# Products of constants into an unread bank, at eight places where TensorE waits between stages

## The chip, the cores and the metric

The kernel runs on one core of a Trainium2 chip. The metric is the device time of one execution in microseconds (us), the median over repeated runs. A second source is one profiled execution, whose trace records each engine's instructions and the clock that was granted to TensorE. That clock has two levels here, 1.2 and 2.4 GHz, shown as 0.50 and 1.00.

## The reference

A two-layer encoder trunk on 1024 tokens of width 1024, all in float32. What matters of it:

```python
for l in range(DEPTH):                      # 2 layers
    proj = _rms_norm(x, norm1_g[l]) @ w_in[l]             # 1024 -> 2144 columns
    dq, dk, dv, cq, ckv, kr, pu = jnp.split(proj, IN_SPLITS, axis=-1)
    # differential attention: 4 heads, two softmaxes each, ALiBi bias, q and k normalised
    # latent attention: q and kv from low-rank latents, a rotary part, 4 heads
    # pooling: centred windows 2, 4, 8, 16
    x = x + jnp.concatenate([o_diff, o_mla, o_pool], axis=-1) @ w_out[l]
    x = x + _hier_moe(_rms_norm(x, norm2_g[l]), ...)      # top group of 4, then 2 of its 8 experts
```

`_hier_moe` finds two experts for each token, gathers the tokens of an expert, runs a gated feed-forward block of 256 hidden columns on them, and adds the weighted rows back.

## The kernel before

The five engines run programs of their own, joined by semaphores; the order of work on each is the order in which its program is written. Tokens are worked in 8 tiles of 128. Each layer has three stages:

- `phase1`, per tile: TensorE transposes the normalised tile (`turn_x`), projects it with `w_in` (`project_first` for the first tile, `project` after it), transposes q and k (`turn_maps`), does the pooling and latent pieces (`turn_rest`), the small up-projections (`up_q`, `up_kv`) and the transposes of the latent heads (`turn_mla`). VectorE normalises in between.
- `phase2`, per tile: for 8 units u, TensorE transposes the probabilities (`turn_probs`), computes the scores of unit u+2 and the product with the values. In the first tile, at u = 2, it also does the `turn_mla` left over from `phase1`. Then comes the output projection, and for the tile before the router product (`route_tile`).
- `phase3`: TensorE ranks the tokens per expert (`rank_tokens`), computes the slots of each pass (`slot_ids`), transposes gathered rows (`turn_rows`), and runs the experts.

A call of `barrier` stands between `phase2` and `phase3`, and another at the layer's end. On each engine it drains the engine, counts `phase_done` up by one, and waits until all five have done so.

PSUM has eight banks of 512 float32 columns. `PA` and `PB` take transposes; each is free for TensorE once ScalarE (`ta_free`) or VectorE (`tb_free`) has copied it out. The tensor `PS` has the other six: scores in banks 0 to 3, values and outputs in 4 and 5. `evacuated(ta)` and `evacuated(tb)` are waits for the latest copy out of `PA` and `PB`. `ident` is the 128x128 identity, and `cst` the tile of constants that holds it, loaded once at the start.

The order of VectorE's program counts at one place. In the first tile of `phase2` it does, in this order: copy `PB` of u = 1, `mix(2)`, two `bias_scores`, `norm_mla` (which raises `mla_normed`), and only then the copy of `PB` for u = 2.

A float32 product appears as two MATMUL records in the trace, and as one in the lists of instructions.

Of the kernel before, what the change touches and what calls it, by code (L numbers as in the profile page):

```python
# [37 lines left out]
HALF = 512  # L38
# [306 lines left out]
def program(nc, x, w_in, w_uq, w_ukv, pool_w, w_out, w_router, w_gate, w_up, w_down,  # L345
# [8 lines left out]
    with ctx, nc.allow_low_precision(reason="whole numbers below 2**24 become indices"):  # L354
# [6 lines left out]
        cst = sb("cst", [P, N_K])  # L361
# [108 lines left out]
        PS = ctx.enter_context(nc.psum_tensor("PS", [P, 6 * HALF], F32))  # L470
# [24 lines left out]
        ident = cst[:, K_ID:K_ID + P]  # L495
# [180 lines left out]
        def _(pe):  # L676
            n = Counts("pe")
# [17 lines left out]
            def evacuated(c, later=0):  # L695

                pe.wait_ge(c.sem, c.value(c.k + 1 - later))


            def turn_x():  # L700
                pe.wait_ge(s.xn_ready, xn.next())
                for c, bank, full, k0 in ((ta, PA, s.ta_full, 0), (tb, PB, s.tb_full, 4)):
                    pe.wait_ge(c.sem, c.next())
                    for k in range(4):
                        t = pe.transpose(bank[:, k * P:(k + 1) * P], xn1[:, (k0 + k) * P:(k0 + k + 1) * P], ident)
                    t.then_inc(full, 1)
# [20 lines left out]
            def turn_maps():  # L727

                pe.wait_ge(s.pj_normed, pjn.next())
                for c, bank, full, c0 in ((ta, PA, s.ta_full, 0), (tb, PB, s.tb_full, HALF)):  # L730
                    pe.wait_ge(c.sem, c.next())
                    for h in range(DH):
                        t = pe.transpose(bank[:, h * P:(h + 1) * P], pj[:, c0 + h * P:c0 + (h + 1) * P], ident)
                    t.then_inc(full, 1)
# [32 lines left out]
            def up_kv():  # L767
                pe.wait_ge(s.tb_free, tb.next())
                pe.matmul(PB[:, :], latT[:, 2, :], wukv[:, :], start=True, stop=True).then_inc(s.tb_full, 1)  # L769

            def turn_mla():
                pe.wait_ge(s.mla_normed, mln.next())
                for c, bank, full, src in ((ta, PA, s.ta_full, qc), (tb, PB, s.tb_full, kc)):
                    pe.wait_ge(c.sem, c.next())
                    for h in range(MH):
                        t = pe.transpose(bank[0:MQ, h * P:(h + 1) * P], src[:, h, :], ident)
                    t.then_inc(full, 1)

            def phase1():
                turn_x()  # L780
                evacuated(ta)
                evacuated(tb)
                project_first()
                pe.wait_ge(s.weights_loaded, wtl.next(4))
                turn_x()
                evacuated(ta)
                evacuated(tb)

                def body(odd, last, first=False):
                    project(0, odd)  # L790
                    turn_maps()
                    project(4, odd)
                    turn_rest(first)
                    project(3, odd)
                    up_q()
                    project(1, odd)
                    up_kv()
                    if not last:
                        turn_x()
                    project(2, odd)  # L800
                    turn_mla()
                pe.wait_ge(s.band_ready, 1)
                body(1, False, True)
                body(0, False)
                steady(pe)
                with n.loop(pe, "p1", 1, NT // 2 - 1):
                    body(1, False)
                    body(0, False)
                body(1, True)
                turn_maps()  # L810
                turn_rest(last=True)
                pe.wait_ge(s.proj_kept, kept.next(5))
# [95 lines left out]
            def phase2():  # L908
                def body(i, odd, first, last):
                    q, q_next = qs[odd], qs[1 - odd]  # L910
                    for u in range(8):
                        turn_probs(u)
                        if u == 2 and first:
                            evacuated(ta)
                            evacuated(tb)
                            turn_mla()
                            values_diff(2, True, 1)
                            evacuated(ta)
                            evacuated(tb)
                        if u <= 5:  # L920
                            scores(q, u + 2)
                        if u == 1 and not first:
                            turn_updated(1)
                        if u == 6:
                            pe.wait_ge(s.od_kept, odk.next())
                            if not first:
                                route_tile()
                        if u == 7:
                            if not last:
                                pe.wait_ge(s.q_loaded, ql.next())  # L930
                                scores(q_next, 0, 12)
                            pe.wait_ge(s.od_ready, odr.next())
                            turn_diff()
                        if u < DH:
                            if not (first and u == 2):
                                values_diff(u, first, int(u == 1 and not first))
                        if u in (5, 7):
                            values_mla(u // 2 - 2, first, int(u == 7))
                    mix_pool(i)
                    if first:  # L940
                        pe.wait_ge(s.wo_loaded, wol.next())
                        pe.wait_ge(s.wr_scaled, wrs.next())
                    else:
                        pe.wait_ge(s.logits_kept, lgk.next())
                    project_out(0)
                    if not last:
                        scores(q_next, 1, 12)
                    project_out(1)
                    biased.next(8)
                    expd.next(12)  # L950

                pe.wait_ge(s.q_loaded, ql.next())
                scores(qs[0], 0)
                up_q()
                scores(qs[0], 1)
                up_kv()
                body(0, 0, True, False)
                with n.loop(pe, "p2", 0, NT // 2 - 1) as j:
                    body(j * 2 + 1, 1, False, False)
                    body(j * 2 + 2, 0, False, False)  # L960
                body(T, 1, False, True)
                turn_updated(2)
                xup.next(2)
                evacuated(ta)
                evacuated(tb)
                route_tile()
                lgk.next()


            def rank_tokens():  # L970
                pe.wait_ge(s.mask_ready, masks.next())
                for i in range(NT):
                    for j in range(i + 1):
                        pe.matmul(PS[:, i * NE:(i + 1) * NE], tri[:, :] if j == i else ones[:, :], mb[:, j, :],
                                  start=(j == 0), stop=(j == i))
                for j in range(NT):
                    t = pe.matmul(PS[:, NT * NE:(NT + 1) * NE], ones[:, :], mb[:, j, :],
                                  start=(j == 0), stop=(j == NT - 1))
                t.then_inc(s.rank_full, 1)
# [51 lines left out]

            def phase3():
                rank_tokens()
                slot_ids(0, 0, 0, True)
                slot_ids(0, 1, 1)
                turn_rows(0)
                slot_ids(0, 2, 0)
                turn_rows(1)

                def body(j, first, last):  # L1040
                    for p in range(6):
                        t, g, r = p % 3, p // 3, p % 2
                        gate_up(t, g, r, int(not (last and p == 5)))
                        if not (first and p == 0):
                            down((t + 2) % 3, (p + 5) % 6 // 3)
                        if not (last and p >= 3):
                            slot_ids(j * 2 + (g + 1), t, 1 - r)
                        turn_hidden()
                        if not (last and p >= 4):
                            turn_rows(r)  # L1050
                body(0, True, False)
                with n.loop(pe, "p3", 1, NPASS // 6 - 1) as j:
                    body(j, False, False)
                body(NPASS // 6 - 1, False, True)
                down(2, 1)
                idr.next()
# [1189 lines left out]
```

## Time and profile before

| | us |
|---|---|
| median of 3 runs | 2203.16 (2203.15 to 2203.23) |
| the profiled execution's own time | 2202.58 |
| its span in the trace | 2200.8 |
| TensorE busy in it | 2001.4 (91%) |
| VectorE / ScalarE / GpSimd busy | 1102.1 / 543.5 / 226.2 |
| mean granted TensorE clock | 0.965 |

The profiled execution is the one the durations come from. Its own time is 0.58 us below the median of the runs. The span runs from the first to the last instruction; the remaining 1.8 us lie around it.

### The profile page before, as it was taken

How to read it: one execution, taken by the hardware profiler on the slowest of the kernel's cores; microseconds unless marked ns; L12 is line 12 of the kernel's file. 1: busy time of each engine (PE TensorE's matmuls, PEld its weight loads, DVE VectorE, ACT ScalarE, POOL GpSimd, SP SyncE). 2: the span in 40 equal slices, each digit the busy share in tenths (PEclk: the TensorE clock that was granted, in tenths of full speed). 3: DMA queues.
4: the chain of work that ended last, by engine and by line, in shares of the span. 5: the costliest groups of instructions: out<-in, count | busy, mean ns of one | idle time of the engine just before them, and what ended most of it. 6: DMA issues, size and time to landing. Idle time of an engine off the chain costs nothing.

```text
span 2200.8 us, 35090 instructions
## 1 busy us (share of the span) xinstructions
PE 2001.4 (91%) x12392; PEld 1063.3 (48%) x12392; DVE 1102.1 (50%) x2291; ACT 543.5 (25%) x1010; POOL 226.2 (10%) x311
## 2 busy tenths in 40 slices
PE   5999988999999779999699999799999996999992
PEld 3555545666666533333155555456666663333330
DVE  3545556666666442323135554666666664323224
ACT  0212123343444211111111111334444441111110
POOL 0000001111111111111000000011111111112110
PEclk9999999999999989999899999899999997999996
DMA  6011031311121479999721210332111116999986
GB/s 246 39 38 56 21 134 49 116 58 57 65 68 48 178 293 403 383 405 393 290 98 73 91 62 19 125 125 76 58 57 57 57 56 261 361 396 396 390 342 265
DMA packets 90488, 368.97 MB, mean 168 GB/s; under 512 B 14208, under 2 KB 15488, under 8 KB 71936
## 3 DMA queue, kind: packets, MB, share of 16 engines
q1 hardware_dynamic: 71936, 312.47, 37.2%
q0 software_dynamic: 13824, 33.58, 3.9%
q10 hardware_dynamic: 4608, 21.37, 2.4%
q8 instruction: 70, 1.15, 0.2%
q14 instruction: 50, 0.41, 0.1%
HBM read 321.23 MB, written 62.91 MB: 175 GB/s over the span
## 4 chain that ended last, share of the span: by engine, by line
PE 70%; issue 11%; DMA 8%; DVE 8%; ACT 1%; POOL 1%; SPq 0%; DVEq 0%; POOLq 0%; ACTq 0%
PE PS L712 17%; PE PS L1006 11%; PE PS L904 9%; DMA work<-h_dram,work 6%; PE PS L1022 6%; PE PS L832 5%; PE PS L854 3%; PE PS L722 3%; PE PS L835 3%; PE PS L867 2%; PE PB L845 2%; PE PA L845 1%; DVE work L1512 1%; DMA qreg<-y_dram 1%; PE PA L995 1%
## 5 line engine op out<-in xcount | busy, mean ns | idle before, releaser
L1006 PE MATMUL PS<-wreg,work 128*32 128x512 f32 x1920 | 284.5, 596 | 0.0
L1307 DVE COPY work<-PB 128x512 f32<-128x512 f32 (+1 forms) x232 | 157.2, 678 | 245.5 <-PE PB L769 103.1
L712 PE MATMUL PS<-wreg 128*128 128x512 f32 (+2 forms) x640 | 237.9, 525 | 1.8 <-ACT wreg L1098 1.8
L904 PE MATMUL PS<-wreg,work 128*128 128x512 f32 x512 | 227.5, 598 | 0.7
L1006 PE MATMUL PS<-qreg,work 128*32 128x512 f32 x1152 | 227.7, 597 | 0.0
L1512 DVE CUSTOM_DVE_ANT_0 work<-PS,wreg 128x1024 f32<-128x1024 f32 x128 | 152.5, 1220 | 94.5 <-PE PS L832 94.3
L1167 ACT ACTIVATE work<-work,mn 128x1024 f32<-128x1024 f32 x128 | 146.8, 1148 | 183.7 <-DVE mn L1512 181.8
L712 PE MATMUL PS<-wreg,work 128*128 128x512 f32 (+2 forms) x480 | 178.3, 524 | 0.0
L712 PEld LDWEIGHTS PS<-wreg 128*128 128x128 f32 x640 | 118.6, 190 | 102.7 <-issue 88.0
L1006 PEld LDWEIGHTS PS<-wreg,work 128*32 128x32 f32 x1920 | 75.4, 110 | 174.1 <-issue 169.4
L1735 DVE TENSOR_TENSOR work<-work,PS 128x256 f32<-128x256 f32 x48 | 20.2, 421 | 269.9 <-ACT work L1241 269.9
L904 PEld LDWEIGHTS PS<-wreg,work 128*128 128x128 f32 x512 | 94.8, 190 | 122.1 <-issue 118.7
L1022 PE MATMUL PS<-wreg,work 128*32 128x512 f32 x960 | 144.4, 592 | 0.0
L854 PEld LDWEIGHTS PS<-qreg,work 128*128 128x128 f32 x1024 | 123.8, 196 | 42.2 <-issue 37.5
L854 PE MATMUL PS<-qreg,work 128*128 128x128 f32 x1024 | 131.7, 283 | 7.0 <-ACT work L1176 7.0
L712 PEld LDWEIGHTS PS<-wreg,work 128*128 128x128 f32 x480 | 88.8, 190 | 74.6 <-issue 63.5
L1022 PE MATMUL PS<-qreg,work 128*32 128x512 f32 x576 | 115.4, 592 | 1.6 <-DVE work L1741 1.6
L1829 POOL TENSOR_TENSOR st<-st,cst 128x1 f32<-128x1 f32 x32 | 17.5, 547 | 882.6 <-DVE st L1372 488.0
L1171 ACT ACTIVATE work<-PS,mn 128x1024 f32<-128x1024 f32 x64 | 71.4, 1115 | 144.8 <-DVE mn L1515 144.8
L1241 ACT ACTIVATE work<-PS 128x256 f32<-128x256 f32 x48 | 18.4, 384 | 330.5 <-PE PS L1006 330.5
L1176 ACT COPY work<-PA 128x512 f32<-128x512 f32 x144 | 83.1, 577 | 62.7 <-PE PA L845 40.3
L1714 DVE COPY work<-PS 128x512 f32<-128x512 f32 x48 | 33.2, 692 | 126.9 <-PE PS L1022 126.9
(213 smaller groups left out, 2777.9 us busy)
## 6 DMA issues: line engine op xcount, KB each, us to landing
wreg<-in_w_gate SPq DMA_DIRECT2D x40, 1024.0 KB, 7.8
wreg<-in_w_up SPq DMA_DIRECT2D x40, 1024.0 KB, 11.4
wreg<-in_w_down SPq DMA_DIRECT2D x40, 1024.0 KB, 12.8
qreg<-in_w_gate SPq DMA_DIRECT2D x24, 1024.0 KB, 6.5
qreg<-in_w_up SPq DMA_DIRECT2D x24, 1024.0 KB, 9.0
qreg<-in_w_down SPq DMA_DIRECT2D x24, 1024.0 KB, 13.3
out<-work SPq DMA_DIRECT2D x32, 512.0 KB, 2.7
wreg<-in_alibi SPq DMA_DIRECT2D x16, 1024.0 KB, 5.5
```

What stands on the lines that cost most here:

```text
L712: t = pe.matmul(PS[:, c * HALF:c * HALF + w], hT1[odd][:, k, :], win[:, k, c0:c0 + w], start=(k == 0), stop=(k == KD - 1))
L722: t = pe.matmul(PS[:, c * HALF:c * HALF + w], hT1[0][:, k, :], win[:, k, c0:c0 + w], start=(k == 0), stop=(k == KD - 1))
L832: t = pe.matmul(S[m % 2][:, ks], q[r, u * P:(u + 1) * P], kT[r, u, ks], start=True, stop=True)
L854: t = pe.matmul(OD[:, u, :], AT[0][:, k, :], V[:, k, u * DV:(u + 1) * DV], start=(k == 0), stop=(k == NT - 1))
L904: t = pe.matmul(OUT[half], catT[:, k, :], wo[:, k, half * HALF:(half + 1) * HALF], start=(k == 0), stop=(k == 5))
L1006: m = pe.matmul(GU[rows, :].rearrange("p (m n) -> p m n", m=2), gT[r][:, k, rows], gate_up_of(home(expert_in(t, b), g))[:, :, k, :], start ...
L1022: m = pe.matmul(DN[rows, ns], hT[:, f, rows], down_of(home(expert_in(t, b), g))[:, f, ns], start=(f == 0), stop=(f == 1))
L1167: act.activation(E[:, m % 4, :], SC[:, m % 2, :], ACT.Exp, scale=-1.0, bias=mn[:, m:m + 1], accum_out=rs[:, m:m + 1]).then_inc(s.exp_done, 1)
L1171: act.activation(E[:, m % 4, :], S[m % 2], ACT.Exp, bias=mn[:, m:m + 1], accum_out=rs[:, m:m + 1]).then_inc(s.exp_done, 1)
L1176: act.copy(dst[:, 0:4, :], PA[:, :].rearrange("p (k t) -> p k t", k=4)).then_inc(s.ta_free, 1)
L1307: t = dve.tensor_copy(dst, src)
L1512: dve.tensor_tensor_reduce(SC[:, m % 2, :], S[m % 2], bias[:, u, :], 1.0, 3.0e38, ALU.add, ALU.min, mn[:, m:m + 1]).then_inc(s.biased, 1)
```

## The change

A helper `fill(n)` issues n products of the identity with the first 512 columns of the constants, 128x512 in float32, into bank 5 of `PS` (bank 3 at one place). Nothing reads the result and no semaphore is raised. It is called at eight places in each layer, always with the same count.

```diff
+            def fill(n, bank=5):
+                for _ in range(n):
+                    pe.matmul(PS[:, bank * HALF:(bank + 1) * HALF], ident, cst[:, 0:HALF], start=True, stop=True)
...
             def phase1():
+                fill(18)
                 turn_x()
+                fill(1)
                 evacuated(ta)
                 evacuated(tb)
                 project_first()
...
                 body(1, True)
+                fill(6)
                 turn_maps()
                 turn_rest(last=True)
...
                         if u == 2 and first:
                             evacuated(ta)
                             evacuated(tb)
+                            fill(4)
                             turn_mla()
                             values_diff(2, True, 1)
...
                 up_kv()
+                fill(3)
                 body(0, 0, True, False)
...
                 route_tile()
                 lgk.next()
+                fill(10)
...
             def phase3():
                 rank_tokens()
+                fill(2)
                 slot_ids(0, 0, 0, True)
                 slot_ids(0, 1, 1)
+                fill(5, 3)
                 turn_rows(0)
```

TensorE at the start of the first tile's `phase1`, in the kernel before (`PA`, `PB`: the transposes of `turn_x`):

```order
1 L1059 UNCONDITIONAL_BRANCH [waits consts_loaded]
2 L1059 ISA
3 L703 ISA [waits xn_ready]
4 L705 MATMUL PA<-cst,work 128x128 [waits ta_free]
5 L705 MATMUL PA<-cst,work 128x128 x3
```

and in the changed kernel:

```order
1 L1071 UNCONDITIONAL_BRANCH [waits consts_loaded]
2 L702 MATMUL PS<-cst 128x512 x18
3 L705 ISA
4 L707 ISA [waits xn_ready]
5 L709 MATMUL PA<-cst,work 128x128 [waits ta_free]
6 L709 MATMUL PA<-cst,work 128x128 x3
```

The 18 products stand behind the wait for the constants and ahead of the wait for the normalised tile.

TensorE in the first tile of `phase2` at u = 2, before (L854 is the product with the values of u = 1, L845 `turn_probs`, L776 `turn_mla`):

```order
333 L854 MATMUL PS<-qreg,work 128x128 x7
334 L845 MATMUL PB<-cst,work 128x128 [waits tb_free,mixed]
335 L845 MATMUL PB<-cst,work 128x128 x3
336 L845 MATMUL PA<-cst,work 128x128 [waits ta_free]
337 L845 MATMUL PA<-cst,work 128x128 x3
338 L697 REGISTER_ALU
339 L697 REGISTER_ALU [waits ta_free]
340 L776 MATMUL PA<-cst,work 96x128 [waits ta_free,mla_normed,tb_free]
341 L776 MATMUL PA<-cst,work 96x128 x3
```

and after:

```order
340 L852 MATMUL PA<-cst,work 128x128 [waits ta_free]
341 L852 MATMUL PA<-cst,work 128x128 x3
342 L697 REGISTER_ALU
343 L697 REGISTER_ALU [waits ta_free]
344 L702 MATMUL PS<-cst 128x512 [waits tb_free]
345 L702 MATMUL PS<-cst 128x512 x3
346 L780 MATMUL PA<-cst,work 96x128 [waits ta_free,mla_normed]
347 L780 MATMUL PA<-cst,work 96x128 x3
```

The wait for `tb_free`, which `turn_mla` had, now stands ahead of the four products.

TensorE at the end of `phase2`, before (L882 is `route_tile`, L542 the barrier, L974 `rank_tokens`):

```order
775 L697 REGISTER_ALU
776 L882 MATMUL PS<-wr,work 128x36 [waits tb_free,ta_free]
777 L882 MATMUL PS<-wr,work 128x36 x7
778 L542 ISA
779 L974 MATMUL PS<-work,tri 128x32 [waits phase_done,mask_ready]
```

and after:

```order
782 L889 MATMUL PS<-wr,work 128x36 [waits tb_free,ta_free]
783 L889 MATMUL PS<-wr,work 128x36 x7
784 L702 MATMUL PS<-cst 128x512 x10
785 L542 ISA
786 L984 MATMUL PS<-work,tri 128x32 [waits phase_done,mask_ready]
```

The ten products stand ahead of the barrier.

## Rows read from the trace of the kernel before

**Rows 1.** The page: the granted clock in 40 equal slices, in tenths
```profile
PEclk9999999999999989999899999899999997999996
```
**Rows 2.** Stretches: length, busy us (instructions) per engine, granted clock, DMA share, GB/s
```profile
314.80:323.40 8.60, 7.76 (x35) 4.59 (x35) 1.21 (x2) 2.84 (x5) 0.00 (x0) 0.50 1.03 412
763.20:772.40 9.20, 0.00 (x0) 0.00 (x0) 6.39 (x27) 0.44 (x2) 0.00 (x0) 0.53 0.77 301
1101.70:1108.50 6.80, 5.76 (x14) 3.75 (x15) 3.29 (x12) 0.79 (x2) 0.00 (x0) 0.50 0.63 205
```
**Rows 3.** Timeline, start of both layers: start, us, engine line op, [idle before <-releaser]
```profile
4.70 0.17 DVE L1803 MEMSET ones<- 128x128 bf16 x1
22.74 1.11 PE L705 MATMUL PA<-cst,work 128*128 128x128 f32 x4 [22.74 <-DVE work L1375]
...
1101.77 1.11 PE L705 MATMUL PA<-cst,work 128*128 128x128 f32 x4 [21.64 <-DVE work L1375]
```
**Rows 4.** Chain of waits at both starts: start, us, engine and line
```profile
25.72 31.10 PE PS L722 x80
...
1089.61 0.01 SPq L539
```
**Rows 5.** Timeline, TensorE from phase1 to phase2 in layer 0, and at full clock
```profile
300.47 7.03 PE L712 MATMUL PS<-wreg 128*128 128x512 f32 x16
...
314.80 1.11 PE L733 MATMUL PA<-cst,work 128*128 128x128 f32 x4 [6.42 <-DVE work L1419]
315.70 1.06 PE L733 MATMUL PB<-cst,work 128*128 128x128 f32 x4
...
344.25 0.60 PE L845 MATMUL PB<-cst,work 128*128 128x128 f32 x4
```
**Rows 6.** Chain of waits, the same stretch
```profile
317.60 1.46 PE PB L752 x16
...
319.89 3.69 PE PS L832 x8
```
**Rows 7.** Timeline, start of phase2's first tile
```profile
332.08 0.66 PE L845 MATMUL PB<-cst,work 128*128 128x128 f32 x4 [2.83 <-DVE work L1527]
333.10 3.29 PE L832 MATMUL PS<-qreg,wreg 64*128 64x512 f32 x8
336.58 1.23 DVE L1512 CUSTOM_DVE_ANT_0 work<-PS,wreg 128x1024 f32<-128x1024 f32 x1 [1.42 <-PE PS L832]
339.52 1.99 PE L832 MATMUL PS<-qreg,wreg 64*128 64x512 f32 x8
```
**Rows 8.** Timeline, u = 2 of that tile
```profile
348.72 0.68 DVE L1307 COPY work<-PB 128x512 f32<-128x512 f32 x1
349.46 1.09 PE L776 MATMUL PA<-cst,work 128*96 128x128 f32 x4 [4.17 <-DVE work L1307]
...
356.31 1.22 DVE L1515 TENSOR_REDUCE mn<-PS 128x1 f32<-128x1024 f32 x1 [2.42 <-PE PS L835]
```
**Rows 9.** Timeline, the barrier behind phase2 in both layers
```profile
761.20 1.95 PE L882 MATMUL PS<-wr,work 128*128 128x36 f32 x16 [1.00 <-DVE work L1307]
765.46 0.19 DVE L1638 TENSOR_REDUCE work<-logits 128x8 f32<-128x32 f32 x1 [2.03 <-SPq L539]
...
1837.77 2.53 PE L882 MATMUL PS<-wr,work 128*128 128x36 f32 x16 [1.01 <-DVE work L1307]
1842.03 0.19 DVE L1638 TENSOR_REDUCE work<-logits 128x8 f32<-128x32 f32 x1 [1.44 <-SPq L539]
```
**Rows 10.** Timeline, start of phase3 in layer 0
```profile
776.13 0.38 PE L986 MATMUL PS<-work 128*128 128x4 bf16 x8 [2.28 <-DVE work L1694]
777.19 0.35 DVE L1702 TENSOR_REDUCE work<-PS 96x1 f32<-96x2 f32 x2
...
783.43 1.12 PE L995 MATMUL PA<-cst,work 128*128 128x128 f32 x4 [5.02 <-DMA work<-h_dram,work]
787.33 7.20 PE L1006 MATMUL PS<-wreg,work 128*32 128x512 f32 x64
```

## The prediction

> **What bounds the kernel now.** I read the page first, then stretches of one microsecond around the dips of the clock, then the timeline and the chain of waits at those places, and last the lists of instructions. The page's clock row [rows 1] shows full clock nearly everywhere. The dips stand at the start, where `phase1` turns into `phase2`, at the start of `phase3`, and at the same three places in layer 2. There TensorE works at 1.2 GHz after a wait: from 314.8 to 323.4 us it is busy 7.76 of 8.60 us at a granted clock of 0.50 [rows 2]. Elsewhere TensorE is nearly always busy and the chain runs through it, so what such a place gains or loses is carried to the end. I take each of the eight calls alone and ask three things: is TensorE really idle there, what releases it, and who waits for TensorE.
>
> **Price of one product.** L712 runs 16 records of the same shape in 7.03 us at full clock, 0.43 us each with the last one's tail taken off [rows 5]. A product is two records: 0.86 us at full clock, 1.71 at half. How long the clock stays low once dense work begins is not shown for these products. The nearest rows bound it from both sides. L832 from 333.10 took 3.29 us against 1.99 at full clock, so a low stretch cost 1.3 us there [rows 7]. The 6.8 us at 0.50 from 1101.7 [rows 2] cost at most 3.4. For a batch that starts low I add 2.1 us, nearer the dense case, and keep 1.3 and 3.4 for the range.
>
> **fill(18), fill(1) at the start.** Before, the transposes of `turn_x` start at 22.74 (layer 1) and 1101.77 (layer 2), both with 1.11 us for four records, which is half speed: the same group takes 0.60 at full clock [rows 3, 5]. The eight transposes lose 0.87 us (as in rows 5, 314.80 to 316.76 against about 1.1), and the 80 records of L722 take 31.1 us [rows 4] where 2144 columns times 16, or 67 shares of 512, would take 28.7 at 0.43, so 2.4 more. A warm start gains 3.2 us. In layer 1 TensorE waits only for the constants, which are complete once `ones` is written at 4.87 [rows 3]. The products run from 5.1 to 5.1 + 15.4 + 2.1 = 22.6, just before the tile is ready: -3.2 us, at worst 1.2 less. In layer 2 the wait is shorter. The barrier opens at 1089.6 [rows 4] and the tile is ready 12.1 us later, but the same 18 products need 17.5: until 1107.2, 5.4 us late (4.6 to 6.7). Less the gain of 3.2, that is +2.2. The single fill(1) covers the copy between `turn_x` and the projection: 0.86 us into a gap of about 1 us, nothing.
>
> **fill(6) before `turn_maps`.** The gap is 6.42 us [rows 5], the products need 5.2, and they start at full clock. They are hidden and the clock stays up. Then: the transposes 0.87 less, L752 1.46 at half clock so 0.73 less, the three transposes behind it 0.83 so 0.4 less, and L832 3.69 against 1.99 less its tail, 1.85 less [rows 6, 7]. All of this is TensorE on the chain, with VectorE idle behind it. Sum -3.9 us per layer; bounds 0 (VectorE or the bias transfer late instead) and -4.3 (half of 8.6 us).
>
> **fill(3) before the first `turn_probs`.** 2.6 us in a gap of 2.83 [rows 7]. It keeps the clock for the scores behind it: 3.29 becomes 1.99, and VectorE waits 1.42 us for exactly these. -1.3 us per layer (0 to -1.4).
>
> **fill(4) at u = 2.** TensorE idles 4.17 us here, but what ends the idle time is VectorE's copy of `PB`, which ends at 349.4 [rows 8]. In the changed order the first of the four products has that very wait. So they don't run in the gap but behind it, on the chain: 3.4 us of work at full clock. If the clock is low at that moment they run slower, but they then shorten the low time of the work behind, which had it before, so the loss stays near 3.4. VectorE waits 2.42 us for TensorE at 356.31, so nothing hides it; only what exceeds a later slack could. +3.4 us per layer (0 to 5).
>
> **fill(10) before the barrier.** The largest term. Before, the last router product ends at 763.15, and the barrier opens when SyncE, waiting for its store of h, arrives: VectorE starts at 765.46, released by SyncE's line [rows 9]. TensorE drains ahead of its own count of `phase_done`, and ten products now stand ahead of that. They end at 763.15 + 8.6 = 771.7 at full clock, so the barrier opens 6.4 us later, and the whole routing on VectorE, which needs nothing of them, starts that much later. In layer 2 the router products took 2.53 us instead of 1.95, so the clock had already fallen [rows 9]: 1840.2 + 8.6 + 2.1 = 1850.9 against 1841.8, 9.1 late, less if the clock rises sooner; I take 8.4. Bounds for the two: 6.4 to 9.8 each. Nor does this buy a warm `rank_tokens`: VectorE still needs 7 us of routing behind the barrier, in which TensorE idles, and TensorE idled 9.2 us at about half clock there before [rows 2]. +14.8 us for both.
>
> **fill(2) and fill(5, 3).** The two start at half clock and take 3.4 us into a gap of 2.28 [rows 10]. The slots come 1.1 us late, of which VectorE, busy until 777.19, feels 0.5. The five need 4.3 us at full clock and 6.4 to 8.5 in fact, in a gap of 5.02: 1.4 to 3.5 late. They give back half of the 3.9 us from 783.43 to 787.33 that ran at half clock. Net -0.5 to +1.6, taken +0.3. Together +0.8 per layer.
>
> **Sum.** -3.2 + 2.2 - 2 x 3.9 - 2 x 1.3 + 2 x 3.4 + 14.8 + 2 x 0.8 = +11.8 us. On the profiled execution's own 2202.6 that is 2214.4. The median of the runs lies 0.6 above that execution: 2215.0 us, 0.54% slower.
>
> **A rule against the trace.** Transposes at 314.80 took 1.11 us at a granted clock of 0.50, and 0.60 at 344.25 [rows 2, 5]. The Trainium skill, TensorE: Matmul & The Clock Gate, Part 4, says that full clock does not engage for transposes. By that rule the 0.87 us of each `turn_maps` and `turn_x` and the 1.9 us of `turn_rows` would not come back, and the sum would be about 7 us higher, 2222. The rows disagree, since the transposes follow the clock.
>
> A second rule, in the same page's Terms: the penalty is about the throttled time times (1 - K/N). The mean clock of 0.965 would mean 154 us at half clock and 77 us to win, so 2126 by that rule with everything recovered. The longest such stretches hold no work: 0.00 us of TensorE in 763.2 to 772.4 [rows 2]. A clock that is up while TensorE idles gains nothing, so the rule as it stands is an upper limit far off.
>
> **The rivals.**
> 1. The barrier isn't delayed: `phase_done` is counted when the drain is issued, not when the products have run. For it: nothing in the trace shows TensorE as the last to arrive. Against it: the drain is there to wait. The term of 14.8 goes: 2200.2, within 0.2%.
> 2. The products are hidden, but VectorE or the bias transfer takes over between the stages: of 7.8 and 2.6 us nothing comes back. For it: VectorE is nearly full from 337 on. Against: it waits 1.42 and 2.42 us for TensorE [rows 7, 8]. 2225.
> 3. fill(4) costs nothing, since its loss is caught up within the first tile. Against it: the wait of 2.42 us. 2208.
> 4. Products of mostly zero constants don't raise the clock: all batches run at half speed. Some 13 and 19 us late at the starts, 4 and 2 at fill(6) and fill(3), 7 at fill(4), 15 at the barriers, 4 in `phase3`: near 2300. Against it: every dense stretch has raised the clock.
> 5. All of the 77 us, or much of it, is won: under 2190.
>
> **How the numbers follow.** Forecast 0.74 (own range 2209 to 2221), rivals 0.08, 0.07, 0.05, 0.03, 0.03. The range runs from 2207 to 2225: it takes in the bounds of the barrier and start terms, and rivals 2 and 3. A change of 0.2% (4.4 us) is about what a measurement can tell here. Slower 0.87, same 0.09, faster 0.04.
>
> **What would show it.** The barrier's release on VectorE at the end of `phase2` comes 6 to 10 us behind the last router product plus what it was, with TensorE named as releaser or its products running until then; `turn_x` of layer 2 starts at the products' end, not at the tile; four products run behind the copy of `PB` at u = 2, with `turn_mla` directly behind; the scores at the start of `phase2` take 1.9 us for 3.7. The prediction is wrong if the barrier opens while the ten products still run, or if the routing is not behind it.

## The result and the profile after

The changed kernel takes 2228.39 us, median of 4 runs (2224.40 to 2233.02), against 2203.15 before: a ratio of 1.0116 with a 95% interval of 1.0096 to 1.0136. It is slower by 25.2 us. The forecast was 2215.0, 11.8 us above the kernel before, so the direction was right and the size was half of what came. The measured time lies outside the forecast range of 2207 to 2225.

The page of the profiled execution (its own time 2227.65, span 2225.6). The first two lines answer to the table of busy times and to [rows 1]; the third is from the chain's shares, the last from the costliest groups (line engine op, count | busy us, mean ns | idle before):

```profile
PE 2083.7 (94%) x12588; PEld 1092.2 (49%) x12588; DVE 1102.6 (50%) x2291; ACT 543.0 (24%) x1010; POOL 225.7 (10%) x311
PEclk9999999999999899999899999999999998999996
PE 70%; issue 10%; DMA 8%; DVE 7%; ACT 1%; PEldq 1%; POOL 1%; SPq 0%; DVEq 0%; PEld 0%; POOLq 0%; ACTq 0%
L702 PE MATMUL PS<-cst 128*128 128x512 f32 x196 | 104.8, 692 | 28.0 <-issue 14.6
```

The mean granted clock rose from 0.965 to 0.976 and TensorE is 82 us busier, yet the kernel is slower. L702, the added products, is 196 records (98 products). A new name in the chain is PEldq, TensorE's own queue: it is the drain of the barrier (9.29 us in layer 1, from 760.74 on).

**The barrier** (timeline of the change, TensorE and VectorE; answers to [rows 9]):

```profile
756.04 2.88 PE L889 MATMUL PS<-wr,work 128*128 128x36 f32 x16 [1.00 <-DVE work L1319]
758.72 11.28 PE L702 MATMUL PS<-cst 128*128 128x512 f32 x20
770.25 0.19 DVE L1650 TENSOR_REDUCE work<-logits 128x8 f32<-128x32 f32 x1 [11.04 <-PEq L539]
```

In the kernel before, SyncE's line released VectorE's first routing instruction after 2.0 us of idle time. Now TensorE's line 539, the drain, releases it after 11.04 us. The ten products take 11.3 us, not 8.6, and the router products 2.88 instead of 1.95. The stretch shows why (columns as in [rows 2]):

```profile
756.00:770.30 14.30, 13.96 (x36) 7.35 (x36) 1.51 (x3) 0.00 (x0) 0.00 (x0) 0.76 0.10 40
```

At 0.76 of full clock over 14.3 us, the clock was at its lower level for 6.8 of them, from 756.9 on.

**The start of layer 2** (timeline, then chain; answers to [rows 3, 4]):

```profile
1098.93 18.70 PE L702 MATMUL PS<-cst 128*128 128x512 f32 x36 [14.56 <-issue]
1117.47 0.60 PE L709 MATMUL PA<-cst,work 128*128 128x128 f32 x4
```
```profile
1092.57 0.01 SPq L539
1092.58 6.36 issue
1098.93 18.70 PE PS L702 x36
```

SyncE, the last to arrive, passes the barrier at 1092.57, but TensorE issues its first product 6.4 us later. VectorE works on the tile from 1099.2 on. In the kernel before it took 6.2 us for that (1095.59 to 1101.77), so the tile is ready near 1105.3, and the transposes wait behind the products until 1117.47, 12 us.

**u = 2 of the first tile** (timeline; answers to [rows 8]):

```profile
342.24 6.17 PE L702 MATMUL PS<-cst 128*128 128x512 f32 x8 [4.18 <-DVE work L1319]
348.24 0.60 PE L780 MATMUL PA<-cst,work 128*96 128x128 f32 x4
```

The idle gap of 4.2 us in front is as long as before; the four products run behind it, 6.0 us, part of it at half clock.

**Where the products are hidden** (timeline; answers to [rows 5, 6]):

```profile
305.89 5.32 PE L702 MATMUL PS<-cst 128*128 128x512 f32 x12
312.48 0.65 PE L737 MATMUL PA<-cst,work 128*128 128x128 f32 x4 [1.27 <-DVE work L1431]
315.66 2.00 PE L839 MATMUL PS<-qreg,wreg 64*128 64x512 f32 x8
```

The eight records of L839 (before: L832) take 2.00 us, where the same timeline of the kernel before has 3.76.

To see where the 25 us came from, I took the start of the same instruction in both timelines, after minus before. The table holds how much each stretch added, in us:

| stretch | forecast, layer 1 | measured | forecast, layer 2 | measured |
|---|---|---|---|---|
| start of the layer, to the second tile's `turn_x` | -3.2 | -2.4 | +2.2 | +8.7 |
| last `turn_maps` to the last `up_q` | -3.9 | -3.6 | -3.9 | -1.9 |
| to `turn_probs` of u = 1 | -1.3 | -1.7 | -1.3 | -1.6 |
| to `turn_probs` of u = 3 | +3.4 | +4.1 | +3.4 | +4.6 |
| rest of `phase2` | 0 | -1.7 | 0 | 0.0 |
| over the barrier, to the first routing instruction | +6.4 | +10.0 | +8.4 | +9.9 |
| to the first expert product | +0.8 | -1.1 | +0.8 | -0.7 |
| rest of `phase3` | 0 | +0.5 | 0 | +1.5 |

The measured columns sum to 24.6, next to 24.8 between the two spans. Stretches without any added product also differ between traces, by up to 2.6 us (the rest of `phase2` in layer 2 of experiment 7's kernel), so a single entry of 1 or 2 us is not sharp.

### The profile page after: what moved, and what is told of

Read it like the earlier page. It is cut to its first block, busy times and chain, and to the rows that moved or that the text cites. A ratio compares the mean times of both kernels' runs of the same rounds, so it can differ in the third digit from the quotient of the medians.

```text
span 2225.6 us, 35484 instructions
## 1 busy us (share of the span) xinstructions
PE 2083.7 (94%) x12588; PEld 1092.2 (49%) x12588; DVE 1102.6 (50%) x2291; ACT 543.0 (24%) x1010; POOL 225.7 (10%) x311
## 4 chain that ended last, share of the span: by engine, by line
PE 70%; issue 10%; DMA 8%; DVE 7%; ACT 1%; PEldq 1%; POOL 1%; SPq 0%; DVEq 0%; PEld 0%; POOLq 0%; ACTq 0%
PE PS L716 17%; PE PS L1016 11%; PE PS L911 10%; DMA work<-h_dram,work 7%; PE PS L1032 5%; PE PS L839 4%; PE PS L861 3%; PE PS L874 3%; PE PS L726 3%; PE PS L842 2%; PE PB L852 2%; PE PS L702 1%; PE PA L852 1%; DVE work L1524 1%; DMA qreg<-y_dram 1%
## 5 line engine op out<-in xcount | busy, mean ns | idle before, releaser
L702 PE MATMUL PS<-cst 128*128 128x512 f32 x196 | 104.8, 692 | 28.0 <-issue 14.6
L1841 POOL TENSOR_TENSOR st<-st,cst 128x1 f32<-128x1 f32 x32 | 17.5, 547 | 887.3 <-DVE st L1384 494.4
```

The source lines that it names most:

```text
L702: pe.matmul(PS[:, bank * HALF:(bank + 1) * HALF], ident, cst[:, 0:HALF], start=True, stop=True)
```

## The experiments

Each kernel was timed in three rounds against the kernel before on the same chip. The kernel before itself ran from 2199.0 to 2208.4 there, so medians are good to 2 or 3 us; where a place is asked about, I read the traces, one for each kernel. "Lag" is the start of an instruction minus its start in the kernel before.

**1. Without fill(10).**

```diff
                 lgk.next()
-                fill(10)
```

Expected: 

> The change without the ten products ahead of the barrier. Theory A: TensorE's drain waits for them, and they cost 9.9 us in each layer (VectorE's first routing instruction moved by that much between the two traces). Expected: 19 to 20 us less than the change, about 2208, VectorE again released by SyncE some 2 to 4 us behind the last router product. Theory B: most of the delay of the barrier would be there anyway, since the router products in front run at half clock; then 5 us or less come back.

Measured: 2209.37 us, ratio 1.0026 (1.0010 to 1.0041), 19 us below the change. The lag of VectorE's first routing instruction is -4.5 us in layer 1 and +7.8 in layer 2, and the last transposes of `phase2` in front of it have the same lags, -4.5 and +7.8. With the products it grew by 9.95 and 9.94 between the same two. VectorE is released by SyncE again, 2.03 us after its last instruction (timeline):

```profile
760.96 0.19 DVE L1649 TENSOR_REDUCE work<-logits 128x8 f32<-128x32 f32 x1 [2.03 <-SPq L539]
```

Theory A holds; this one call was 19 to 20 of the 25 us.

**2. fill(10) alone**, on the kernel before.

Expected: 

> The kernel before with the ten products ahead of the barrier and nothing else. Theory A: the barrier opens when they end, 8.6 us of products plus 3.4 us of low clock less the 2.1 us by which TensorE came early: 8.3 to 9.9 us per layer, 17 to 20 in all, 2220 to 2224. Theory B: part of the cost with all products was due to the others around it; 13 us or less.

Measured: 2221.78 us, ratio 1.0071 (1.0054 to 1.0088). The barrier adds 8.3 us in both layers (lags -1.0 to +7.3, and +11.4 to +19.7). Theory A: the cost is the call's own. The timeline shows the ten products in 10.5 us, 3.4 of them (762.7 to 766.1) at a granted clock of 0.50:

```profile
760.18 1.95 PE L886 MATMUL PS<-wr,work 128*128 128x36 f32 x16 [1.00 <-DVE work L1312]
761.96 10.53 PE L702 MATMUL PS<-cst 128*128 128x512 f32 x20
```

**3. Does the clock decide between 6.4 and 9.9?** One more product in the gap of 1 us before the router product.

```diff
                 turn_updated(2)
                 xup.next(2)
+                fill(1)
                 evacuated(ta)
```

Expected: 

> The change with one more product, between the last transposes of phase2 and the wait for their copies, a gap of 1.0 us. Theory A: the ten products cost 9.9 us and not 6.4 because the clock has fallen during the sparse router work in front of them, so that they run 3.4 us longer; one product of 0.9 us in that gap keeps the clock up: 3 us less per layer, 2222. Theory B: the clock falls there all the same, and nothing changes or 1 us is lost: 2228 to 2230.

Measured: 2223.48 us, ratio 1.0079 (1.0055 to 1.0102), 5 us below the change. Timeline and stretch of that kernel:

```profile
757.85 1.02 PE L702 MATMUL PS<-cst 128*128 128x512 f32 x2
759.01 1.95 PE L889 MATMUL PS<-wr,work 128*128 128x36 f32 x16
760.79 8.83 PE L702 MATMUL PS<-cst 128*128 128x512 f32 x20
```
```profile
755.00:770.00 15.00, 13.69 (x49) 6.82 (x47) 3.15 (x6) 1.74 (x3) 0.55 (x1) 1.00 0.17 71
```

Full clock throughout, 8.8 us for ten products, and the barrier adds 6.6 us in each layer (lags -2.2 to +4.4, and +11.4 to +18.0). That is the forecast's arithmetic at full clock, and theory A. What made it 9.9 was half clock for 6.8 us, which costs 3.4.

Five kernels here have the ten products without this added one (the change and experiments 2, 4, 6 and 8). Of their ten barriers, four add 9.9 us and six add 8.3; without the ten products the step moves by at most 0.1 us.

**4. Without fill(18)**, and **5. fill(18) alone** on the kernel before.

Expected of 4: 

> The change without the 18 products at the start of a layer. Theory A: in layer 2 they cost 12 us and give back 3, in layer 1 they win 2 to 3, so taking them out wins 6 to 8 us: about 2221. TensorE's first transposes of layer 2 then start 3 to 4 us later than in the kernel before plus whatever was lost ahead. Theory B (my forecast's sum: 5.4 late, 3.2 won in layer 2, 3.2 won in layer 1): taking them out costs 1 us, about 2229.

Expected of 5: 

> The kernel before with the 18 products at the start of each layer and nothing else. Theory A: layer 1 wins 2 us, layer 2 loses 12 and wins 2: plus 8, 2212. Theory B (they start right at the barrier): the first transposes of layer 2 come 5.4 us late and the sum is about minus 1, 2203.

Measured: 2216.66 us (1.0065, 1.0045 to 1.0085) without it, 12 us below the change; 2209.12 us (1.0024, 1.0015 to 1.0034) with it alone. By the lags: alone, it wins 2.7 us in layer 1 to the second tile, and in layer 2 the first transposes come 12.9 us later relative to the last expert product (-3.9 to +9.0) and 2.8 come back. Without it, that step is -0.2 us (5.1 to 5.0), and the second tile 1.5 earlier again. Theory A in both, though the gain of removing it was larger than expected (6 to 8 us). Of the 12 us, some 3 are no part of the 18 products: in that trace the layer 2 barrier adds 8.3 us and not 9.9, and fill(6) wins 3.5 us in layer 2 and not 1.9.

**6. The 18 products once, ahead of the loop over layers.**

```diff
             pe.wait_ge(s.consts_loaded, 22)
+            for _ in range(18):
+                pe.matmul(PS[:, 5 * HALF:6 * HALF], ident, cst[:, 0:HALF], start=True, stop=True)
             with pe.Fori(0, DEPTH) as layer:
```

Expected: 

> The change with its 18 products issued once, ahead of the loop over the layers, instead of at the start of each layer. Theory A (the gap of layer 2 is about 6 us long and the products run 12 us past it): layer 1 keeps its gain of 2 us, layer 2 loses nothing: 10 us less than the change, about 2218, and TensorE's first transposes of layer 2 start where VectorE has the tile ready. Theory B (the products in layer 2 pay back most of their delay): within 3 us of the change, 2225 or more.

Measured: 2214.34 us, ratio 1.0046 (1.0029 to 1.0062), 14 us below the change. That is theory A, and 4 us more than it expected: in this trace too the layer 2 barrier adds 8.3 us, and fill(6) wins 3.5 us in layer 2. Layer 1 keeps its lag of -2.3 at the second tile. In layer 2 the transposes start when VectorE is done:

```profile
1106.39 1.11 PE L709 MATMUL PA<-cst,work 128*128 128x128 f32 x4 [21.32 <-DVE work L1388]
```

**7. The 6 us behind the barrier.** The kernel before, with SyncE's loads for the next layer's first tile behind the barrier.

```diff
-                with sp.If(layer < DEPTH - 1):
-                    load_x_combined(0)
-                with sp.Else():
+                with sp.If(layer > DEPTH - 2):
                     load_outputs()
                 barrier(sp, phase)
+                with sp.If(layer < DEPTH - 1):
+                    load_x_combined(0)
```

Expected: 

> The kernel before with SyncE's three loads for the first tile of layer 2 issued behind the layer's barrier, not ahead of it. It tells apart why all engines resume 6 us after the barrier of layer 1. Theory A: the instructions at the loop's start are fetched by the same DMA engines, behind those 1.5 MB; without them ahead, the engines resume within 3 us of the barrier. Theory B: the 6 us belong to the jump itself; they stay. The time of the whole should move by 2 us at most either way.

Measured: 2204.34 us, ratio 1.0007 (0.9996 to 1.0018), no change. In the chain of that kernel:

```profile
1087.42 0.01 SPq L539
...
1087.64 3.20 issue
```

In the kernel before the same piece reads:

```profile
1089.83 5.82 issue
```

GpSimd resumes 3.2 us behind the barrier instead of 5.8. So 2.6 us of the gap hang on those 1.5 MB being ahead. The barrier itself opens 2.2 us earlier, too (1087.42 for 1089.61), since SyncE no longer issues the loads before it arrives. The total is unchanged because VectorE now waits for the loads: it starts the tile at 1095.22, in the kernel before at 1095.59.

The DMA queues name what else happens in the gap. In the kernel before (queue, kind: packets, MB, share), the first 3.1 us behind the barrier, 1089.62 to 1092.7, hold data alone:

```profile
q1 hardware_dynamic: 333, 1.23, 99.4%
```

and the rest, 1092.7 to 1095.6, where the engines resume:

```profile
q1 hardware_dynamic: 51, 0.14, 13.5%
q8 instruction: 1, 0.02, 3.9%
q14 instruction: 5, 0.04, 3.9%
```

The change has the same six instruction packets from 1096.0 to 1098.7, ahead of its first product at 1098.93. With the loads behind the barrier, five of them run from 1087.9 to 1090.3, and GpSimd resumes at 1090.84. So in all three kernels instructions arrive late in the gap, and the first engine resumes 0.2 to 0.6 us after the last of these packets, as theory A has it. The releaser itself is in no row, so that the engines wait for these packets is inferred from this order in three traces.

**8. fill(4) ahead of the two waits.**

```diff
+                            fill(4)
                             evacuated(ta)
                             evacuated(tb)
-                            fill(4)
                             turn_mla()
```

Expected: 

> The change with the four products at u = 2 ahead of the two waits for the copies, not behind them. Theory A: they then run in the idle 4.2 us and cost nothing; the loss of 3.7 and 4.3 us measured at that place goes, about 8 us, and the clock is kept for the work behind, which in the kernel before ran 3 to 4.7 us at half clock: another 1.5 to 2 us each. Expected 2217 to 2220. Theory B: VectorE takes over as the bound, since it has slack of 2.4 us only: 5 us in all, 2223.

Measured: 2213.47 us, ratio 1.0048 (1.0034 to 1.0062), 15 us below the change. Theory A, and more than it expected (8 to 11). From u = 1 to u = 3 the lags now fall by 1.9 us (-7.7 to -9.5) and 1.4 us (3.1 to 1.7), where they rose by 4.1 and 4.6: 12.0 us. Another 1.7 us is a shorter barrier in layer 1. The timeline has the products in the gap:

```profile
337.81 3.60 PE L702 MATMUL PS<-cst 128*128 128x512 f32 x8
342.15 0.64 PE L780 MATMUL PA<-cst,work 128*96 128x128 f32 x4 [0.74 <-DVE work L1319]
```

**9. fill(6) and fill(3) alone.**

Expected: 

> The kernel before with fill(6) and fill(3) alone, the two that lie in real gaps at full clock. Theory A: they win 3.6 and 1.6 us in layer 1, and 2 to 3.6 and 1.4 to 1.6 in layer 2: 8 to 10 us below the kernel before, about 2194. Theory B: what they win is given back later, by a clock that falls at other places: 2199 or more.

Measured: 2195.62 us, ratio 0.9960 (0.9945 to 0.9974), faster than before. fill(6) wins 2.0 us in each layer here, fill(3) 1.6 in each. Theory A in kind; the sum of the two is 7.2, below the 8 to 10 expected. The gain of fill(6) comes in two sizes: of the 18 layers in the nine kernels that have it, eleven show 3.5 to 3.6 us and seven 1.9 to 2.1. In all seven the clock is at 0.50 for 3.4 us, from 2.0 to 2.4 us behind the start of `turn_maps` on; in the eleven it stays at 1.00 there. For fill(3) the step is -1.6 in all 18. But it is -1.6 also in both layers of experiment 7's kernel, which has no products, and 0 to +1.4 in experiments 2 and 5: the trace of the kernel before has the clock low there, and not every trace does. So fill(3) makes sure of the full clock at that place, and its gain over an average run is somewhat below 1.6; the eight layers without it are too few to say by how much.

**10. Products in idle gaps only.** 14 ahead of the loop over layers, 3 at each layer's start, fill(1), fill(6) and fill(3) as they were, fill(4) ahead of the waits, none ahead of the barrier, fill(5) behind it, fill(2) and fill(5, 3).

Expected: 

> Products only where TensorE idles and nobody waits for it: 14 ahead of the loop over layers, 3 at the start of each layer, 1 behind turn_x, 6 before turn_maps, 3 before the first turn_probs, 4 at u = 2 ahead of the waits for the copies, none ahead of the barrier, 5 behind it, 2 and 5 at the start of phase3. Theory A: layer 1 wins 2.4 at its start, 2 to 3.6, 1.6 and 2.2 in the changeover and 1 to 2 at phase3; layer 2 the same but 1 to 2 at its start: 16 to 22 us below the kernel before, 2182 to 2187. Theory B: the gains of places don't add, since the clock falls elsewhere instead: 2193 or more.

Measured: 2184.94 us, ratio 0.9923 (0.9907 to 0.9940), theory A. Layer 2 begins

```profile
1085.93 5.46 PE L702 MATMUL PS<-cst 128*128 128x512 f32 x6 [15.94 <-issue]
1091.18 0.74 PE L709 MATMUL PA<-cst,work 128*128 128x128 f32 x4
```

with the three products in 5.3 us of half clock, inside the 6 us between the start of VectorE's work and its end. The gap behind the barrier is 7.3 us here (1078.60 to 1085.93). From the first to the second tile's transposes the lag falls by 2.6 us.

**11. The kernel of experiment 10 without the products behind the barrier and at the start of `phase3`.**

Expected: 

> The kernel with products only in idle gaps, without the ones behind the barrier and in the start of phase3. Theory A: those win about 1 us per layer by a faster turn of the first gathered rows, so this one is 2 to 4 us slower, about 2187 to 2189. Theory B: the clock behind the barrier is worth nothing, since VectorE and the gathers set the time there: the same 2185.

Measured: 2184.67 us, ratio 0.9917 (0.9900 to 0.9934), which fits theory B; a loss of 2 us would lie at the edge of what four runs can tell. In the trace with them, the products behind the barrier speed up the first turn by 0.9 and 0.3 us. This is the simpler of the two best kernels, 17 to 20 us below the kernel before.

## Why the prediction missed, point by point

- **What bounds, and the direction**: right. The chain ran through TensorE and each place carried to the end.
- **fill(18), layer 2: the step that failed.** I let the products start as the barrier opens, at 1089.6. They start 6 us later: the chain of the kernel before has the piece of 5.82 us named "issue" right behind the barrier's row in [rows 4] (shown in experiment 7), and I left it out. So I counted the whole 12.1 us to the ready tile as time in which products could hide, and only the last 6.2 were. The step was +8.7 us for a forecast of +2.2. The price of the 18 products, 17.5 us forecast, was 18.5.
- **fill(18), layer 1**: forecast -3.2 with fill(1); -2.4 came. The products end at 22.84, about as forecast, and the first transposes start 0.58 us late, but in the other kernels' traces that lag is -0.1 to +0.7 too. Without the 18 it was -0.5, so they earn 1.9.
- **fill(10)**: the mechanism was right, SyncE gave way to TensorE's drain as the releaser, and the term was mis-sized: +14.8 forecast, +19.9 measured. I had taken full clock in layer 1, because the clock fell only after the router products there [rows 2, 9]. The same sparse work stood in front, and in the change it fell before them. Experiment 3 gives the price at full clock, 6.6. In the other four kernels with the ten products the price is 8.3 six times and 9.9 twice, so 9.9 in both layers was partly chance; my 6.4 for layer 1 was too low for all of them. The bounds I gave, 6.4 to 9.8 for each layer, held nearly to the end; both layers landed on the upper one. That the products buy no warm `rank_tokens` was right: the clock was at 0.50 again from 774.
- **fill(4)**: the position behind the wait was right, forecast +3.4 each, measured +4.1 and +4.6; experiment 8 shows the whole of it gone when the call moves ahead of the waits. I argued that a low clock there would be paid back by the work behind. The products ran 6.0 us instead of 3.4, and less than that came back.
- **fill(6)**: forecast -3.9 each; -3.6 in layer 1, -1.9 in layer 2, and 2.0 in each layer of experiment 9. The products are hidden as forecast, but the clock can still fall in the short waits behind them, as here in layer 2, and that makes the smaller of the two sizes in experiment 9. The stretches behind `turn_maps` in layer 1 and layer 2 of the change:

```profile
312.50:318.00 5.50, 4.66 (x36) 2.89 (x37) 1.36 (x3) 2.84 (x5) 0.00 (x0) 1.00 1.03 413
1408.00:1413.00 5.00, 4.52 (x27) 2.64 (x27) 0.88 (x2) 2.15 (x5) 0.00 (x0) 0.66 1.02 410
```

- **fill(3)**: forecast -1.3, measured -1.6 each. VectorE's whole wait of 1.42 went. As experiment 9 shows, part of this gain is the low clock of one trace of the kernel before.
- **fill(2) and fill(5, 3)**: forecast +0.8 each, measured -1.1 and -0.7. I had the five products at 6.4 us or more, partly at half clock; they took 4.5, within the gap. They did raise the clock in time for the transposes, 0.71 us for four instead of 1.12:

```profile
788.47 0.71 PE L1005 MATMUL PA<-cst,work 128*128 128x128 f32 x4 [0.88 <-DMA work<-h_dram,work]
```

- **Transposes and the clock**: four transposes take 0.65 us at 312.48 where they took 1.11. The Trainium skill, TensorE: Matmul & The Clock Gate, Part 4, has transposes without full clock; this trace disagrees, and its sum of 2222 was nearer the result only by chance.
- **The rivals**: rival 1, a barrier that isn't delayed, fell to the releaser PEq L539. Rival 2 did not happen: all the savings between the stages reached the end, though VectorE bounds part of the tile. Rival 3 fell with experiment 8. Rival 4 fell: the clock rose from 0.50 to 1.00 at 763.7, while the ten products ran. Its description was off, too: only the stationary identity is mostly zero, and of the 512 columns that pass through, 384 hold cosines and sines, so these runs say nothing of products of zeros. Rival 5 fell: the mean clock rose from 0.965 to 0.976 while the time grew by 25 us, and the best kernels here won 17 to 20 us, not 77.
- **The sum**: 12.8 us too little. Of it 6.5 lie in the start of layer 2, 5.1 in the barriers, 2.3 in fill(6) and 1.9 in fill(4); the start of `phase3` gave back 3.4.

## What to carry to other kernels

Work that only keeps the clock up is free where the engine is idle and ahead of the wait that ends the idle time, and it costs its full length, or twice that at half clock, behind that wait. Ahead of a barrier it costs the same, less the time by which TensorE used to arrive early. Look up who releases the gap, count the products for the shortest of the gaps that one call serves, and price them at half clock if the work in front is sparse. Of these 49 products per layer, nine in two real gaps won 7 us alone, and with the calls moved into gaps and the ten ahead of the barrier left out the kernel won 17 to 20; those ten cost 20 over the two layers.

## What the runs showed of the hardware

- Behind the barrier at the end of layer 1, where the loop starts its second pass, TensorE, VectorE, ScalarE and GpSimd began nothing for 5.8 to 7.3 us (kernel before, change, experiment 10), and ScalarE and GpSimd for 3.2 us when 1.5 MB of loads were not issued just ahead of it. Six packets of the queues named "instruction" came late in that gap (experiment 7).
- The clock fell in the sparse end of `phase2`, between short waits, while TensorE worked on and off (0.50 from 756.9 on in the change); one added product in a wait of 1 us kept it at 1.00 from 755 to 770 (experiment 3).
- Runs of one kernel spread by 9 us: 2224.4 to 2233.0 for the change, and 2199.0 to 2208.4 for the kernel before. In the traces, dips of the clock come at somewhat different places in stretches of code that are the same, and the price of the ten products (8.3 or 9.9 us) and the gain of fill(6) (2.0 or 3.6 us) each come in two sizes. That this is the cause of the spread is argued, not shown.
